# Hybrid decoder block on eight cores: scores and exponentials three units ahead, the mask multiply two, four buffers for P, and a pair's rows scaled one slot after their reciprocals

**Profiler page.** The page is one execution under the profiler, slowest core; times in us unless marked ns, Lnnn a source line. Parts: engine busy times, 40 slices in busy tenths (PEclk is TensorE's granted clock), DMA queues, the critical chain, the costliest instruction groups (busy, mean ns, idle before and its releaser), DMA issues.

```text
span 2025.0 us, 35155 instructions; the slowest of 8 cores (1998.1 to 2025.0 us)
## 1 busy us (share of the span) xinstructions
PE 1808.6 (89%) x12096; PEld 933.8 (46%) x12096; DVE 905.1 (45%) x1262; ACT 923.8 (46%) x1569; POOL 425.5 (21%) x355
## 2 busy tenths in 40 slices
PE   4777869878889888887789999999999999999997
PEld 2333436544455555454444444444444444444443
DVE  4676726656666776777742230412304123041102
ACT  4565526766678788676542230422303223032221
POOL 0212330000000000101032341423414234142240
PEclk9888989989999999899899999999999999999998
DMA  9555247865554354313154526645266453664433
GB/s 223 150 133 149 101 97 105 123 114 97 97 108 86 74 109 113 77 41 105 53 198 154 186 98 218 218 143 194 101 218 216 140 190 110 218 206 144 150 135 115
DMA packets 72779, 278.72 MB, mean 138 GB/s; under 512 B 7840, under 2 KB 20512, under 8 KB 62752
## 3 DMA queue, kind: packets, MB, share of 16 engines
q1 hardware_dynamic: 67104, 241.30, 36.5%
q0 software_dynamic: 5504, 35.16, 12.3%
HBM read 273.85 MB, written 54.53 MB: 162 GB/s over the span
## 4 chain that ended last, share of the span: by engine, by line
PE 72%; issue 8%; DVE 7%; ACT 6%; DMA 6%; DVEq 0%; ACTq 0%; SPq 0%; POOL 0%; POOLq 0%
PE ps L988 22%; PE ps L905 21%; PE ps L858 8%; PE ps L885 5%; PE ps L955 4%; PE ps L931 3%; PE ps L814 3%; DMA xt<-x_own 2%; PE ps L868 2%; DVE P L1396 2%; DMA mixs<-att 2%; ACT acc L1134 1%; ACT rec L1138 1%; PE ps L799 1%; DMA wqkv<-w_qkv 1%
## 5 line engine op out<-in xcount | busy, mean ns | idle before, releaser
L988 PE MATMUL ps<-W2b,aT 128*128 128x512 bf16 x2048 | 443.3, 379 | 0.0
L905 PE MATMUL ps<-hn2T,W1b 128*128 128x512 bf16 x1984 | 440.9, 380 | 0.7 <-ACT rl L1174 0.7
L702 POOL TENSOR_TENSOR aT<-rl 128x512 bf16<-128x512 f32 x256 | 273.5, 1080 | 531.7 <-ACT rl L1174 531.7
L1126 ACT ACTIVATE P<-ps 128x1024 bf16<-128x1024 f32 x288 | 291.5, 1021 | 116.5 <-PE ps L931 114.4
L988 PEld LDWEIGHTS ps<-W2b,aT 128*128 128x128 bf16 x2048 | 200.4, 98 | 241.6
L905 PEld LDWEIGHTS ps<-hn2T,W1b 128*128 128x128 bf16 x1984 | 193.5, 98 | 232.7 <-issue 3.0
L858 PE MATMUL ps<-hnT,wqkv 128*128 128x512 bf16 x1152 | 283.1, 391 | 1.9 <-DMA wqkv<-w_qkv 1.6
L1174 ACT ACTIVATE rl<-ps 128x512 f32<-128x512 f32 x256 | 151.4, 597 | 271.3 <-PE ps L905 228.2
L1437 DVE TENSOR_TENSOR h<-h,ps 128x512 f32<-128x512 f32 x64 | 44.0, 688 | 509.6 <-PE ps L988 509.6
L955 PE MATMUL ps<-P,vaug 128*128 128x128 bf16 (+1 forms) x1920 | 180.2, 234 | 85.4 <-DVE P L1396 82.3
L1180 ACT ACTIVATE junkc<-h 128x512 bf16<-128x512 f32 x64 | 40.4, 631 | 403.3 <-DVE h L1437 396.1
(11 more groups left out here) (95 smaller groups left out, 1505.0 us busy)
## 6 DMA issues: line engine op xcount, KB each, us to landing
W2b<-w2s SPq DMA_DIRECT2D x128, 512.0 KB, 8.6
W1b<-w1s SPq DMA_DIRECT2D x62, 1024.0 KB, 9.1
xt<-x_own SPq DMA_DIRECT2D x32, 512.0 KB, 7.9
h<-x_res SPq DMA_DIRECT2D x32, 512.0 KB, 7.6
out<-ot SPq DMA_DIRECT2D x32, 512.0 KB, 6.2
wqkv<-w_qkv POOLq DMA_DIRECT2D x12, 768.0 KB, 11.3
xt<-x_halo SPq DMA_DIRECT2D x16, 512.0 KB, 5.0
w1s<-w_ff POOLq DMA_DIRECT2D x8, 1024.0 KB, 14.0
```

Of the source, the lines that this page charges most:

```text
L702: gp.tensor_tensor(out=aT[:, f, :], in0=rl[n % 2][:], in1=rl[n % 2][:], op=ALU.mult).then_inc(aT_done, 1)
L905: m = pe.matmul(ps[:, bk, :], lhsT=W1b[w1_buf(n)][:, c, cc * 128:(cc + 1) * 128], rhs=hn2T[T % 2][:, c, :], start=c == 0, stop=c == 7)
L988: m = pe.matmul(ps[:, blk, :], lhsT=aT[:, f, blk * 128:(blk + 1) * 128], rhs=W2b[n % NW2][:, cc, :], start=g == 0 and cc == 0, stop=g == 7 ...
L1126: act.activation(out=P2[U % 3][:], in_=ps[:, sA:sA + 2, :], func=AF.Exp).then_inc(exp_done, 1)
```

**Timings so far.**

| | us |
|---|---|
| median of 3 runs (range) | 2022.97 (2021.86 to 2029.61) |
| profiled execution | 2026.08 |
| its span, core 7, the slowest | 2025.0 |
| spans of the other cores | 1998.1 to 2021.5 |
| attention, first `pv` to last | 307.8 to 1018.0 |

**Computes.**

```python
DILATED_PATTERNS = ((128, 1), (512, 4), (2048, 16))
def dilated_window_attention(q, k, v, slopes, window, dilation):
    ...
    scores = jnp.einsum('brhnqd,brhnkd->brhnqk', qs, kb)
    ...
    scores = scores + alibi[None, None, :, None]
    scores = jnp.where(valid[None, None, None], scores, -jnp.inf)
    m = jnp.max(scores, axis=-1, keepdims=True)
    p = jnp.exp(scores - m)
    l = jnp.sum(p, axis=-1, keepdims=True)
    o = jnp.einsum('brhnqk,brhnkd->brhnqd', p, vb) / l
    lse = (m + jnp.log(l))[..., 0]
def mixture_of_dilations(q, k, v, slopes):
    ...
    w = jax.nn.softmax(jnp.stack(lses, axis=0), axis=0)
    return jnp.sum(w[..., None] * jnp.stack(outs, axis=0), axis=0)
def reference(...):
    ...
    mixed = jnp.concatenate([rms_norm(attn, attn_out_g[l]), rms_norm(gmlp, gmlp_out_g[l])], axis=-1)
    h = h + mixed @ w_out[l]
    hn = rms_norm(h, norm2_g[l])
    h = h + jnp.square(jax.nn.relu(hn @ w_ff1[l])) @ w_ff2[l]
    return rms_norm(h, final_norm_g)
```

**Modification.**

- TensorE issues `qk` three units ahead (was two), ScalarE `exp` three ahead (was two), VectorE `bias` two ahead (was one). P has four buffers instead of three.
- `rec` has one buffer instead of two, and the sum of the sizes stays the same; each half of its partitions is used in turn, so `recip` of a piece now waits for `scale_attn` of two pieces before (was four).
- `RECIP_AT`: slots 1, 4, ..., 22 become 2, 5, ..., 20, 22; in pair 11 slots 1, 3, ..., 15 become 2, 4, ..., 16. `scale_attn` stands in the slot after, by the new table `SCALE_AT`: slots 3, 6, ..., 21, 23, and in pair 11 3, 5, ..., 17.
- Each projection tile comes one even slot earlier: the first tile of pair P+1 in slot 2 of pair P (was 4), the last of a pair's own in slot 0 (was 2). The eleventh tile of pair 0 is computed ahead of the loop.

```diff
-    rec = place("rec", [128, 2, 512], F32)
-    P2 = [place("P2_%d" % i, [128, 2, 512], BF16) for i in range(3)]
+    rec = place("rec", [128, 512], F32)
+    P2 = [place("P2_%d" % i, [128, 2, 512], BF16) for i in range(4)]
...
-            if k < 4:
-                items.append(("pj", P) + PJ[10 + k // 2])
+            if k < 2:
+                items.append(("pj", P) + PJ[11])
             elif P < 11:
-                items.append(("pj", P + 1) + PJ[k // 2 - 2])
+                items.append(("pj", P + 1) + PJ[k // 2 - 1])
...
-    RECIP_AT = {(P, 1 + (3 if P < 11 else 2) * e): e for P in range(1, 12) for e in range(8)}
+    RECIP_AT = {(P, 2 + 2 * e if P == 11 else min(2 + 3 * e, 22)): e for P in range(1, 12) for e in range(8)}
+    SCALE_AT = {(P, k + 1): e for (P, k), e in RECIP_AT.items()}
...
-    PRE2 = [("pj", 0) + x for x in PJ[6:10]] + [("v", 0, 0, g) for g in range(3)]
+    PRE2 = [("pj", 0) + x for x in PJ[6:11]] + [("v", 0, 0, g) for g in range(3)]
...
-        qk(0, 0, 0)
-        qk(0, 0, 1)
+        for u in range(3):
+            qk(0, 0, u)
         for n, (P, k) in enumerate(SLOTS):
-            if n + 2 < len(SLOTS):
-                P1, k1 = SLOTS[n + 2]
+            if n + 3 < len(SLOTS):
+                P1, k1 = SLOTS[n + 3]
                 qk(P1, k1 // 8, k1 % 8)
...
-            if U >= 3:
-                act.wait_ge(pv_mm, U - 2)
-            act.activation(out=P2[U % 3][:], in_=ps[:, sA:sA + 2, :], func=AF.Exp).then_inc(exp_done, 1)
+            if U >= 4:
+                act.wait_ge(pv_mm, U - 3)
+            act.activation(out=P2[U % 4][:], in_=ps[:, sA:sA + 2, :], func=AF.Exp).then_inc(exp_done, 1)
...
-            if n >= 4:
-                act.wait_ge(attn_done, n - 3)
-            act.activation(out=rec[nps, ch % 2, :], in_=den, func=AF.Exp, scale=-1.0).then_inc(rec_done, 1)
+            if n >= 2:
+                act.wait_ge(attn_done, n - 1)
+            act.activation(out=rec[nps, :], in_=den, func=AF.Exp, scale=-1.0).then_inc(rec_done, 1)
...
         bias(0, 0, 0)
+        bias(0, 0, 1)
         for n, (P, k) in enumerate(SLOTS):
-            if n + 1 < len(SLOTS):
-                P1, k1 = SLOTS[n + 1]
+            if n + 2 < len(SLOTS):
+                P1, k1 = SLOTS[n + 2]
                 bias(P1, k1 // 8, k1 % 8)
...
-            if (P, k) in RECIP_AT:
-                scale_attn(P - 1, RECIP_AT[(P, k)] // 2, RECIP_AT[(P, k)] % 2)
+            if (P, k) in SCALE_AT:
+                scale_attn(P - 1, SCALE_AT[(P, k)] // 2, SCALE_AT[(P, k)] % 2)
             accumulate(P, k // 8, k % 8)
```

More of the change, by code:

```diff
@@ L955, in pv @@
                     m = pe.matmul(ps[:, 4 + U % 2, o:o + nq * 128], lhsT=vb[:, vid(d, r, kb), 64 * hh:64 * hh + 128],
-                                  rhs=P2[U % 3][:, hh, col:col + 128 * nq], start=first, stop=last, skip_group_check=True)
+                                  rhs=P2[U % 4][:, hh, col:col + 128 * nq], start=first, stop=last, skip_group_check=True)
             m.then_inc(pv_mm, 1)
@@ L1219, in act_program @@
             evac_fill(k)
-        exp(0, 0, 0)
-        exp(0, 0, 1)
+        for u in range(3):
+            exp(0, 0, u)
         for n, (P, k) in enumerate(SLOTS):
-            if n + 2 < len(SLOTS):
-                P1, k1 = SLOTS[n + 2]
+            if n + 3 < len(SLOTS):
+                P1, k1 = SLOTS[n + 3]
                 exp(P1, k1 // 8, k1 % 8)
@@ L1394, in bias @@
                 v.wait_ge(wt_in[wb], 16 * (P // 2 + 1))
-            pv4 = P2[U % 3][:].rearrange("p h (j k) -> p h j k", k=256)
+            pv4 = P2[U % 4][:].rearrange("p h (j k) -> p h j k", k=256)
             v.tensor_tensor(out=pv4, in0=pv4, in1=wt[wb][:, :, pi, :].unsqueeze(2).broadcast_to([128, 2, 2, 256]), op=ALU.mult).then_inc(bias_done, 1)
@@ L1431, in scale_attn @@
             v.tensor_tensor(out=att[nps, ch * 512:(ch + 1) * 512],
-                            in0=acc[P % 2][nps, hh, ch * 512:(ch + 1) * 512], in1=rec[nps, ch % 2, :], op=ALU.mult).then_inc(attn_done, 1)
+                            in0=acc[P % 2][nps, hh, ch * 512:(ch + 1) * 512], in1=rec[nps, :], op=ALU.mult).then_inc(attn_done, 1)
         def add_h2(T, h, blk):
```

**Outcome.** New time over old: 0.961, so faster.

The changed kernel takes 1943.82 us in the median of 4 runs (1941.04 to 1946.01), the kernel before 2022.41 us on the same chip (2016.19 to 2029.61). The ratio is 0.961, with a 95% interval from 0.9574 to 0.9645. The forecast was 1946.

The account below looks back on a forecast made before the run. It took TensorE, 89% busy, to be held by VectorE waiting at the scaling for reciprocals and the `att` store. Gains by pair summed to 78.1 us: 2026.08 to 1948, then 1946 since the runs' median was 3.1 lower; range 1937 to 1958.

Parts of the forecast that it names:

- The mechanism: VectorE's scaling, a slot behind its reciprocal, waits for almost nothing; idle time before it falls from 198 to under 50 us.
- rival C: Reciprocal and scaling wait on each other through the single `rec` buffer; ten pairs lose 5 us each, 2073 us; chance 0.02.
- The ordinary pair: Pairs without special losses take 48.8 us, between bounds of 47.96 (TensorE never waits) and 53.5 (nothing gained).
- The weights: `wqkv` loads get 16 us before their first tile; TensorE waits 3.5 us in pair 1, 2 in pair 2, no other.
- The store of `att`: First scaling of pairs 2 to 5 stands some 8 us behind the store; about 1 us wait in pair 2, none later.
- Pair 8: Gain copies on ScalarE cost 5 us, GpSimd's squares hold a multiply for 3.5, slow clock 0.5; 7.3 us gained.
- The greater lead alone would be worth little: With only the multiply a slot earlier, the accumulation would hold `pv` instead, one multiply (0.6 us) earlier.
- The start: Ahead of pair 0: one more projection tile under the 11.50 us halo wait, three scores before the loop; 1 us gained.
- A: ScalarE takes VectorE's place: TensorE waits for exponentials and evacuations, an ordinary pair takes 51 us, total 1968; chance 0.18.
- B: Transfers late everywhere: weights 3.5 us in eight more pairs, store 2 us in four, some slow clock; 1986 us; chance 0.07.
- D: VectorE still waits at its scaling, `pv` waits for the accumulation, only the store's waits go; 1990 to 2020 us; chance 0.05.
- E: GpSimd does not hold the multiply and pairs run at 48.0 us; 15 us less, 1931; chance 0.10.

Follow-up runs that it names:

- eight-piece runs: Changed kernel with GpSimd's two 7.0 us attention squares cut into eight instructions each: 1933.38 us; with early weight loads and spread gain copies too: 1927.34 and 1932.23 us.
- the last variant: Changed kernel with early weight loads, paced squares, spread gain copies, conversions four slots earlier, old leads and three P buffers: 1922.84 us, ratio 0.9541.

**Why the prediction was right, and where it wasn't.**

**The mechanism held.** VectorE's idle time ahead of the scaling fell from 198.2 us to 39.9, under the 50 that I had named; `pv` no longer waits for the multiply, but for two waits behind one that GpSimd holds. The kernel with the old leads shows the cause: the slots with the early tiles give 0.9649. Where the rest stands I had wrong: 26.6 us of it are in pairs 1 to 10, some 2.7 in each, where nobody waits for VectorE, and 11.1 in the MLP's first tiles.

**That 1946 is so near 1943.82 is in part luck.** Several terms are off by up to 10 us and cancel. Against the forecast the five ordinary pairs gave 10.2 us more and pair 10 gave 6.6 more; pairs 1 and 2 gave 4.7 less and the start 6.2 less. The sum of 78.1 us, taken from the median of the kernel before, would also have been 1944.9 and not 1946. In rival C the 57.3 us are the mean of eleven pairs; the ten that scale took 58.3 in the mean, which makes its loss some 39 us instead of 50.

**The ordinary pair was mis-sized.** I took 48.8 us and called 47.96 the bound from below, TensorE's busy time of pairs 6 and 7. Measured is 46.76, with TensorE busy all the time, for the same 486 matmuls. The busy time of before held 1.2 us a pair that isn't work (the last section says what it is): a sum of busy time from a stretch full of short stalls isn't a floor. Over the five pairs 3 to 7 this is 5 x 2.04 = 10.2 us too little gain. Pair 0 had 47.18 us busy, with 0.24 us idle in it; I read that row and didn't draw the bound from it.

**The weights cost more than their waits.** The step "TensorE waits 3.5 us in pair 1 and 2 us in pair 2, and in no other" had the places right; measured are 4.79 and 3.80. The landings, 18.8 and 18.2 us, were like the 18.0 to 19.5 of the earlier trace rows; but only 14.1 and 14.6 us passed from the issue (347.74 and 401.39) until TensorE stood still, not the 16 that I had counted. The larger error is the price: I put nothing on the clock behind them. With tiles at 3.57 us instead of 1.90, pairs 1 and 2 lie 6.9 and 8.3 us above an ordinary pair, not 3.5 and 3 (in pair 2 another 1.16 us is a stop of the kind told of below). Against a lower floor that is 8.7 us more, which the mis-sized pairs more than paid for.

**The store of `att`.** I expected a rest of 1 us in pair 2. There was none, and one of 1.57 us in pair 9, where nobody waited for VectorE. The move of the scaling did it, as the experiment with old tiles shows; the earlier tiles, on which I had also counted, added 3.4 us of cover.

**Pair 8** took 57.88 us, forecast 57.8, but from other terms: by its thirds (15.15, 22.02 and 20.71 us, beside 15.15, 16.44 and 15.17 in pairs 3 to 7) the gain copies cost 22.02 - 16.44 = 5.6 us (forecast 5) and the squares 20.71 - 15.17 = 5.5 and another 1.7 in pair 9 (forecast 4 in all); the lower floor hid the difference. TensorE waits 3.83 and 4.67 us for what the multiply holds up (forecast 3.5 and 3.9). The second stands 6 us behind the start of pair 11, where I had put it at the end of pair 10: pairs 10 and 11 together, up to the last unit's `pv`, were forecast at 130.6 us and take 124.7.

The Trainium skill, "SBUF — State Buffer", section "Who interferes with whom", has the multiply blocked for the whole of GpSimd's instruction because that was issued first. The trace agrees: 6.95 us beside squares of 7.03 that started 0.63 us earlier. In the eight-piece runs it agrees in part. With pieces in turn with the multiplies it costs 0.3 us each. But one multiply that started 0.21 us behind the first piece was held for 8.36 us, through seven more pieces that all started later than it did. There the measurement decides, not the order.

**"The greater lead alone would be worth little"** was wrong. It gives 38 us by itself, in spite of the new 11.8 us of waits for the q tile. The working was right for one stall (0.6 us), but it was never multiplied by their number and never held against their size. It did no harm to the sum only because the slots remove the same stalls.

**The start** was to give 1 us. From the transposes behind the halo's values to the first `pv` pass 7.72 us before and 8.66 now: the third scores ahead of the loop cost 0.9 us. In the other kernels it is alike: 5.9 to 7.7 us with two scores ahead, 6.8 to 9.0 with three. When the halo's values land differs more from core to core than between kernels, so a gain from the tile under their wait can't be seen.

**The rivals.** A: ScalarE is not the bound: TensorE waits 4.1 us for it, all in pair 8, and with 43.6 us in a pair it still isn't. B: no weights are late from pair 3 on. C: the single `rec` closes no ring; pairs 3 to 7 run without idle time of TensorE. D: the waits that it names are gone. E: the multiply is held.

**What to carry to other kernels.**

Where an engine's strict order puts a consumer straight behind its producer on another engine, move the consumer one slot on before deepening any buffer: here the slots (with the early tiles) gave 3.5%, the greater lead and the fourth buffer 1.9%, and both together 3.7 to 3.9%. A greater lead reaches sooner for what another engine prepares: here the scores waited for a q tile until the tiles came one even slot earlier. Price a short stall by its size times its number, and price a stall of TensorE with the slow clock behind it: here 4.79 us of waiting cost 6.9. When the floor is read from busy time, read it from a stretch without stalls.

**What the runs showed of the hardware.**

- TensorE's busy time of the same 486 matmuls at full clock was 47.96 us a pair with short stalls among them and 46.76 without. The records show why. The matmuls' own lengths are the same, but neighbours overlap by some 0.16 us, and at a wait there is no overlap. Pairs 6 and 7 of the kernel before have 16 such breaks: 16 x 0.16 = 2.6 us of the 2.4 measured for the two.
- GpSimd instructions on SBUF issued back to back can either let a multiply of VectorE in between them (0.8 to 1.6 us for the multiply) or hold it through all eight (8.36 us). Both were seen with the same code, at different places. Three back to back held it for 3.38 us. One thing goes with it on all eight cores of every such run: the multiply that was held had started 0.21 us behind the first piece, and those that were let in had started 0.63 or 1.0 us behind it. They also stand in different slots, and no run separates the two, so what decides stays open. Pieces a slot apart, paced by a semaphore, held no multiply above 1.22 us.
- In pairs 0 to 3 TensorE stops now and then, sometimes inside a group of matmuls, with no wait in the trace ("issue"): 1.36 us once in the kernel before, 1.16 in the changed one, 3.02 and 2.71 with the weights earlier, 6.21, 3.41 and 2.40 in the last variant. Moving the conversions moved the stop (4.14 us) and didn't remove it. The traces show what ends it. Among the DMA packets are some of 16 KB on a queue that the profile calls "instruction", about one in 10 us; this is the only one from 408 to 412 us in the run with the weights earlier:

```profile
q8 instruction: 1, 0.02, 2.8%
```

It starts at 408.92 and takes 1.78 us, and TensorE goes on at 411.81, 1.1 us behind its end. Over all 14 traces and their cores TensorE stops so for more than 0.9 us in 115 places of the attention, and in 113 of them it goes on 1.0 to 1.7 us behind the end of such a packet. A moment taken at random between 320 and 480 us lies so in 6% of the cases. So these are waits for TensorE's own instructions. Why the packets come late isn't shown; that the transfers of pairs 0 to 3 are in their way (a share of 1.04 around one of them) is argued from the place alone.
